# A transformer layer with expert retrieval: where the last gate's weights are loaded, and by which queue

## The chip, the cores and the metric

One Trainium2 chip; the program runs on all 8 cores, each of which computes 64 of the 512 tokens and shares nothing with the others while it runs. The metric is the device time in microseconds (us) of the slowest core. TensorE is PE in the views, VectorE is DVE, ScalarE is ACT, GpSimd is POOL and SyncE is SP.

## What is computed

The last sub-layer, cut to what matters here. Everything is float32, D is 1024.

```python
# c: (1, 1024); w_mod: (1024, 6 * 1024)
sh1, sc1, gt1, sh2, sc2, gt2 = split(silu(c) @ w_mod + b_mod, 6)
...
hx2 = modulate(rms_norm(x, g_pre2), sh2, sc2)
q = hx2 @ w_pq                      # 8 heads, two halves of 128 each
i1, i2 = top 16 of q_half @ k1, k2  # per head; 16 best of the 256 sums
y = sum over the chosen experts of softmax weight * gelu(u_exp[i] . hx2) * v_exp[i]
x = x + gt2 * rms_norm(y, g_post2)
```

The change deals with `gt2`, one vector of 1024 numbers that is a product of `silu(c)` with a 1024 x 1024 part of `w_mod`: 4 MB of weights that nothing needs before the last line.

## The kernel before, in words

All weights stream from HBM in tiles of 128 partitions, mostly 1 MB (128 rows of 8 KB). `LOADS` is the order in which SP issues them, `USED` the order in which PE reads them; a tile goes to one of 12 slots of `raw` (early ones also to the ring `uv`), and SP waits for `piece_used`, a count of the tiles that PE is done with, before it loads over an old one. So SP's queue (q1 in the views) is a stream that runs as far ahead as free slots allow.

The experts are gathered in 64 slots, numbered 0 to 63 (`SLOTS`). Token t of a core lies on partitions t and t+64, which share the heads, so slot n fetches one expert for each of 128 (token, head) rows: 128 rows of 8 KB, 1 MB. POOL issues these as indirect DMAs (line 371, queue q0) into a ring of 8 buffers (`N_UV`); gather n waits until slot n-8 is used. For slot n DVE takes the dot product (line 1234), ACT the gelu (919), DVE makes a diagonal matrix of the weights (1241), and PE adds two products of 512 columns to bank 6 (720), after which `uv_used` rises and POOL may issue again. The first gather waits for the indices of the first eight experts, the end of a long chain through pq0, the scores and DVE (`idx_first`). PE and ACT also do the projections pq2 and pq3 between slots, at the slots of `PRODUCT_AT`.

The gate's 4 MB lie in five tiles: `gt2` 0, 1 and 2 hold two row blocks k of 128 rows each (k = 0 to 5), `gt2` 3 and 4 one each (k = 6, 7; 0.5 MB). SP issues 0 and 1 between pq1 and pq2, before any gather. PE multiplies them at slot 38 (`GATE_AT`), after it has put the vector `g_post2` and the bias into PSUM (`spread`, `spread_rows`, line 440). The tiles 2, 3 and 4 (`late`) SP issues once gather 62 has landed, and PE multiplies them after slot 63 (`wide`, line 413), with the sum of squares of y (`y_sums`, line 730) after the first two products. Then DVE multiplies y by the gate (1262), scales and adds x (1263) for all 512 columns, and SP and ACT store 64 partitions each (335, 931). After the slots of `UNREAD` (57 to 62) PE does two products that nobody reads (line 724).

Of the kernel before, what the change touches and what calls it, by code (L numbers as in the profile page):

```python
# [18 lines left out]
ALU = mybir.AluOpType  # L19
# [27 lines left out]
CH = 512  # L47
# [17 lines left out]
C_BMOD, C_C, C_PRE1, C_GQ, C_GKV, C_SGU, C_END = 0, 16, 32, 40, 42, 43, 51  # L65
# [2 lines left out]
ROW_OF = {"mod8": 2, "mod9": 3, "mod4": 4, "mod5": 5, "mod6": 6, "mod7": 7, "gt2": 8, "g_pre2": 10, "g_post1": 12, "g_post2": 14}  # L68
ROWS = 16
# [45 lines left out]
SLOT_OF, LOAD_OF, BEFORE, LAST_IN = places()  # L115
# [14 lines left out]
def layer(nc, inp, out):  # L130
    with ExitStack() as top:
        sems = {}

        def sem(name):
            if name not in sems:
                sems[name] = top.enter_context(nc.semaphore(name))
            return sems[name]
# [18 lines left out]
        uv = over("uv", "uv_ring", 0, [P, N_UV, 2 * D])  # L156
# [41 lines left out]
        ident = sb("ident", [P, P])  # L198
# [12 lines left out]
        silu_c = sb("silu_c", [P, KD, COLS])  # L211
        rows_in = sb("rows_in", [P, CH])
# [41 lines left out]
        def st(n, i=1):  # L254
            return stat[:, n:n + i]
# [15 lines left out]

        def piece_loaded(eng, c, h):
            i = PIECE_AT[c, h]
            eng.wait_ge(w_in[SLOT_OF[i]], 16 * LOAD_OF[i])

        def loaded(c, h):
            r = SLOT_OF[PIECE_AT[c, h]]
            return raw[:, r, :] if r < N_RAW else uv[:, r - N_RAW, :]

        def proj_done(eng, c):  # L280

            eng.wait_ge(piece_used, PIECE_AT[c, parts(c) - 1] + 1)

        def stack_taken(eng, c):

            i = PROJ.index(c)
            eng.wait_ge(stack_read[i % 2], i // 2 + 1)
# [20 lines left out]
        @block.sync  # L308
        def _(sp):
            sp.dma_start(vecs[:, :], inp["vecs"]).then_inc(sem("vecs_in"), 16)  # L310
            for c, h in LOADS:
                i = PIECE_AT[c, h]
                if (c, h) == late[0]:

                    sp.wait_ge(uv_in[(SLOTS - 2) % N_UV], 16 * ((SLOTS - 2) // N_UV + 1))
                if BEFORE[i] is not None:

                    sp.wait_ge(piece_used, BEFORE[i] + 1)
                elif SLOT_OF[i] == N_RAW + 3:

                    sp.wait_ge(sem("kv_full"), NKT)
                src = inp[c][h] if c != "gt2" or h < 3 else inp[c][3][:, (h - 3) * D:(h - 2) * D]
# [11 lines left out]
            sp.wait_ge(sem("out_done"), 1)  # L334
            sp.dma_start(out[:, 0:CH], y_out[0:OWN, :]).then_inc(sem("stored"), 16)
            sp.wait_ge(sem("stored"), 16)

        @block.gpsimd
        def _(pool):
# [21 lines left out]
            for n in range(SLOTS):  # L361
# [7 lines left out]
                else:  # L369
                    pool.wait_ge(sem("uv_used"), n - N_UV + 1)  # L370
                nc.gpsimd.indirect_dma_start(out=uv[:, n % N_UV, :], out_offset=None, in_=inp["experts"],  # L371
                                             in_offset=bass.IndirectOffsetOnAxis(ap=idx[:, n:n + 1], axis=0)).then_inc(uv_in[n % N_UV], 16)

        @block.tensor
        def _(pe):
            def stack_free(c):
# [20 lines left out]
                    turn(between)  # L397
                half(c, 1, tokens, OWN)

            def wide(c, quarters, tokens, between=None):  # L400

                b = PROJ.index(c) % 2
                for q in quarters:
                    if q == 0:
                        stack_free(c)
                        if c in ROW_OF:
                            spread_rows(c, b, stop=False)
                    piece_loaded(pe, c, q)
                    w = loaded(c, q).rearrange("p (k n) -> p k n", k=2)
                    ks = range(2 * q, 2 * q + 2) if c != "gt2" or q < 3 else [q + 3]  # L410
                    for k in ks:
                        for h in range(2):
                            last = nc.tensor.matmul(half_rows(h, b), tokens[:, k, 0:OWN] if c != "gt2" else tokens[:, k, 0:1].to_broadcast([P, OWN]), w[:, k - ks[0], h * CH:(h + 1) * CH], start=k == 0 and c not in ROW_OF, stop=k == KD - 1)  # L413
                        if between and k == 2 * quarters[0]:
                            between()
# [291 lines left out]
            for n in range(SLOTS):  # L707
                if n in PRODUCT_AT:
                    proj(f"pq{PRODUCT_AT[n]}", h2T)
                if n - TURN_AFTER in PRODUCT_AT:  # L710
                    turn(f"pq{PRODUCT_AT[n - TURN_AFTER]}")
                if n - SCORE_AFTER in PRODUCT_AT:
                    scored(PRODUCT_AT[n - SCORE_AFTER])
                if n == GATE_AT:
                    spread("g_post2")
                    wide("gt2", (0, 1), silu_c)

                pe.wait_ge(sem("diag_set"), n + 1)
                for h in range(2):
                    last = nc.tensor.matmul(half_rows(h, 6), diag[:, n % 8, :], uv[:, n % N_UV, D + h * CH:D + (h + 1) * CH], start=n == 0, stop=n == SLOTS - 1)  # L720
                last.then_inc(sem("uv_used"), 1)
                if n in UNREAD:
                    for h in range(2):
                        nc.tensor.matmul(half_rows(h, 7), ones[:, 0:OWN], x_nat[:, :], start=True, stop=True)
# [620 lines left out]
```

## Time and profile before

| what | us |
|---|---|
| median of 3 runs (428.81 to 430.53) | 428.88 |
| the profiled execution, device time | 428.64 |
| its span, on core 4, the slowest | 426.7 |
| spans of the eight cores | 421.7 to 426.7 |

The profile shows core 4 of one execution. The span runs from its first to its last instruction; 1.9 us of the device time lie outside it. Three of the columns matter most here: the granted clock of PE (PEclk, 1.00 is 2.4 GHz and 0.50 is 1.2 GHz), the mean busy share of the core's 16 DMA engines, and the GB/s that they moved. A share is a mean over 16 engines, so that 0.06 is one of them.

### The profile page before, as it was taken

How to read it: one execution, taken by the hardware profiler on the slowest of the kernel's cores; microseconds unless marked ns; L12 is line 12 of the kernel's file. 1: busy time of each engine (PE TensorE's matmuls, PEld its weight loads, DVE VectorE, ACT ScalarE, POOL GpSimd, SP SyncE). 2: the span in 40 equal slices, each digit the busy share in tenths (PEclk: the TensorE clock that was granted, in tenths of full speed). 3: DMA queues.
4: the chain of work that ended last, by engine and by line, in shares of the span. 5: the costliest groups of instructions: out<-in, count | busy, mean ns of one | idle time of the engine just before them, and what ended most of it. 6: DMA issues, size and time to landing. Idle time of an engine off the chain costs nothing.

```text
span 426.7 us, 3580 instructions; the slowest of 8 cores (421.7 to 426.7 us)
## 1 busy us (share of the span) xinstructions
PE 313.3 (73%) x1266; PEld 116.5 (27%) x1266; DVE 186.0 (44%) x451; ACT 77.7 (18%) x182; POOL 86.0 (20%) x77
## 2 busy tenths in 40 slices
PE   1769899999999995868119656776565794666875
PEld 0258666633344221223102210221011120010211
DVE  0074634222330121034459568644885354444551
ACT  1023214151341100012302210300030000000020
POOL 1030000000000000001503543434434424443100
PEclk9999999999999998789657675865556578555597
DMA  8999999999999999999999999999999999999963
GB/s 222 335 340 342 319 342 336 339 323 351 344 329 348 343 344 339 326 344 341 334 351 343 342 341 323 340 338 333 334 346 345 334 305 333 339 340 341 346 188 109
DMA packets 20452, 138.82 MB, mean 325 GB/s; under 512 B 2561, under 2 KB 3009, under 8 KB 4306
## 3 DMA queue, kind: packets, MB, share of 16 engines
q1 hardware_dynamic: 10992, 71.28, 49.8%
q0 software_dynamic: 9216, 67.11, 46.1%
q8 instruction: 10, 0.16, 0.2%
q10 hardware_dynamic: 226, 0.20, 0.1%
q14 instruction: 8, 0.07, 0.1%
HBM read 138.32 MB, written 0.26 MB: 325 GB/s over the span
## 4 chain that ended last, share of the span: by engine, by line
DMA 48%; PE 39%; DVE 6%; issue 4%; ACT 1%; SPq 0%; POOL 0%; DVEq 0%; ACTq 0%; POOLq 0%
DMA uv<-in_experts,idx 37%; PE PS L413 10%; PE PS L389 7%; DMA raw<-in_o 7%; PE PS L720 4%; PE PS L482 4%; DMA raw<-in_mod 3%; DMA raw<-in_gt 2%; PE PS L600 2%; PE PS L599 2%; PE PS L460 1%; PE PS L440 1%; PE PS L641 1%; DVE wkv L299 1%; PE PS L530 1%
## 5 line engine op out<-in xcount | busy, mean ns | idle before, releaser
L720 PE MATMUL PS<-uv,diag 128*64 128x512 f32 x256 | 104.3, 914 | 76.9 <-DVE diag L1241 76.8
L371 POOL DMA_INDIRECT uv<-in_experts,idx x64 | 80.5, 1257 | 262.3 <-DVE idx L1144 147.9
L1234 DVE SCALAR_TENSOR_TENSOR uv<-uv,h2n 128x1024 f32<-128x1024 f32 x64 | 78.5, 1227 | 80.9 <-DMA uv<-in_experts,idx 80.5
L720 PEld LDWEIGHTS PS<-uv,diag 128*64 128x64 f32 x256 | 17.7, 180 | 154.1 <-DVE diag L1241 133.0
L919 ACT ACTIVATE dots<-dots 128x1 f32<-128x1 f32 x64 | 12.9, 202 | 170.8 <-DVE uv L1234 170.6
L389 PE MATMUL PS<-raw,silu_c 128*32 128x512 f32 x160 | 23.5, 691 | 14.3 <-DMA raw<-in_mod 14.3
L1241 DVE TENSOR_SCALAR diag<-stacked_i,dots,gate_w 128x64 f32<-128x64 f32 x64 | 20.0, 312 | 3.2 <-ACT dots L919 3.2
L482 PE MATMUL PS<-wkv,xT_all 128*128 128x192 f32 x96 | 18.4, 351 | 3.2 <-DVE wkv L299 3.2
L389 PE MATMUL PS<-raw,h2T 128*64 128x512 f32 x64 | 18.7, 735 | 0.8 <-ACTq L762 0.8
L482 PEld LDWEIGHTS PS<-wkv,xT_all 128*128 128x128 f32 x96 | 17.0, 206 | 6.5 <-DMA xT_all<-in_xT_all 4.8
L413 PE MATMUL PS<-raw,hT 128*64 128x512 f32 x72 | 16.5, 598 | 0.0
L1086 DVE TENSOR_TENSOR stk<-PS,rows_in 128x512 f32<-128x512 f32 x6 | 4.1, 691 | 19.6 <-PE PS L389 19.5
L413 PE MATMUL PS<-raw,silu_c 128*64 128x512 f32 x32 | 10.8, 835 | 2.1 <-DMA raw<-in_gt 2.1
L1040 DVE TENSOR_REDUCE top_s<-PS 128x1 f32<-128x768 f32 x4 | 3.8, 958 | 17.8 <-PE PS L600 17.8
L969 DVE TENSOR_REDUCE ssum<-sq 128x128 f32<-128x1024 f32 x6 | 11.3, 1907 | 0.6 <-ACT sq L778 0.4
L389 PE MATMUL PS<-raw,hT 128*128 128x512 f32 x24 | 11.1, 605 | 0.0
L389 PEld LDWEIGHTS PS<-raw,silu_c 128*32 128x32 f32 x160 | 4.0, 115 | 25.2 <-issue 18.7
L943 DVE TENSOR_TENSOR modT<-PS,vecs 128x8 f32<-128x8 f32 x4 | 0.7, 164 | 22.1 <-PE PS L460 22.1
L389 PEld LDWEIGHTS PS<-raw,h2T 128*64 128x64 f32 x64 | 5.6, 174 | 13.5 <-issue 12.4
L748 ACT COPY stk<-PS 128x512 f32<-128x512 f32 x8 | 4.7, 586 | 25.0 <-PE PS L389 25.0
L1114 DVE TENSOR_TENSOR spare<-PS,gt_nat 128x512 f32<-128x512 f32 x1 | 0.7, 692 | 16.4 <-ACT squares_out L870 16.4
L299 POOL TENSOR_TENSOR wkv<-raw,a 128x768 f32<-128x768 f32 x2 | 3.6, 1820 | 20.8 <-DVEq L960 20.8
(249 smaller groups left out, 342.5 us busy)
## 6 DMA issues: line engine op xcount, KB each, us to landing
raw<-in_mod SPq DMA_DIRECT2D x20, 1024.0 KB, 21.3
raw<-in_pq SPq DMA_DIRECT2D x8, 1024.0 KB, 34.7
raw<-in_ga SPq DMA_DIRECT2D x4, 1024.0 KB, 23.8
xT_all<-in_xT_all SPq DMA_DIRECT2D x3, 1024.0 KB, 29.9
raw<-in_v SPq DMA_DIRECT2D x3, 1024.0 KB, 18.8
raw<-in_u SPq DMA_DIRECT2D x3, 1024.0 KB, 17.6
raw<-in_pa SPq DMA_DIRECT2D x3, 1024.0 KB, 21.4
raw<-in_o SPq DMA_DIRECT2D x3, 1024.0 KB, 27.5
```

Of the source, the lines that this page charges most:

```text
L299: return engine.tensor_tensor(wkv[:, v, rows, :], w, a1[:, rows, v:v + 1].to_broadcast([P, HALF, KV]), ALU.mult)
L371: nc.gpsimd.indirect_dma_start(out=uv[:, n % N_UV, :], out_offset=None, in_=inp["experts"], in_offset=bass.IndirectOffsetOnAxis(ap=idx[:, ...
L389: last = nc.tensor.matmul(stack_bank(c)[rows, :], columns[:, k, 0:width], w[:, k - h * HALF, :], start=k < groups, stop=k >= KD - groups)
L413: last = nc.tensor.matmul(half_rows(h, b), tokens[:, k, 0:OWN] if c != "gt2" else tokens[:, k, 0:1].to_broadcast([P, OWN]), w[:, k - ks[0] ...
L482: last = nc.tensor.matmul(kv_bank(t // 2)[:, t % 2, :], xT_all[:, t // 2, k, t % 2 * P:(t % 2 + 1) * P], wkv[:, int(t >= NXT), k, :], star ...
L599: nc.tensor.matmul(PS[:, b + n, 0:k1 - k0], q, ckvT[:, k0:k1], start=True, stop=False)
L600: last = nc.tensor.matmul(PS[:, b + n, 0:k1 - k0], qr, krT[0:ROPE, k0:k1], start=False, stop=True)
L720: last = nc.tensor.matmul(half_rows(h, 6), diag[:, n % 8, :], uv[:, n % N_UV, D + h * CH:D + (h + 1) * CH], start=n == 0, stop=n == SLOTS - 1)
L919: nc.scalar.activation(dots[:, n:n + 1], dots[:, n:n + 1], ACT.Gelu_apprx_tanh).then_inc(sem("acts_set"), 1)
L969: nc.vector.tensor_reduce(ssum[:, t * P:(t + 1) * P], sq[t % 2][:, :, :].rearrange("p k t -> p t k"), AX.X, ALU.add).then_inc(sem("ssum_se ...
L1234: nc.vector.scalar_tensor_tensor(out=u, in0=u, scalar=1.0, in1=h2n[:, :], op0=ALU.mult, op1=ALU.mult, accum_out=dots[:, n:n + 1]).then_inc ...
L1241: nc.vector.tensor_scalar(diag[:, n % 8, :], stacked_i[:, :], dots[:, n:n + 1], gate_w[:, n:n + 1], ALU.mult, ALU.mult).then_inc(sem("diag ...
```

## The change

1. `gt2` 0 and 1 leave their place ahead of pq2. SP issues them last: tile 0 when gather 38 has landed, tile 1 when gather 46 has, each in two DMAs, of 120 rows and of 8 rows. PE multiplies them at slot 54 in place of 38.
2. The second half, in four tiles now, is issued by POOL right behind gather 63, on the gathers' own queue. Nothing of it waits for a landing.
3. The last row block (k = 7) is split by columns: tile 4 holds columns 0 to 255 and tile 5 columns 256 to 511 of each half. The gate is added up in two banks of 256 columns (`gate`), twice as many products of half the width; DVE's last two operations and the stores are in two halves too, and the first half runs when tile 4 is used.
4. `y_sums` stands ahead of all late products, and the unread products follow slot 63 too.

```diff
+FEW = 120
+GATE_SENT = {0: 38, 1: 46}
+COL = CH // 2
...
-GATE_AT = 38
-UNREAD = range(SLOTS - 7, SLOTS - 1)
+GATE_AT = 54
+UNREAD = range(SLOTS - 7, SLOTS)
...
-LOADS[LOADS.index(("pq2", 0)):LOADS.index(("pq2", 0))] = [("gt2", 0), ("gt2", 1)]
-LOADS += late
+LOADS += [("gt2", 0), ("gt2", 1)] + late
...
@@ sync
-                if (c, h) == late[0]:
-                    sp.wait_ge(uv_in[(SLOTS - 2) % N_UV], 16 * ((SLOTS - 2) // N_UV + 1))
+                if (c, h) in late:
+                    break
+                if c == "gt2":
+                    n = GATE_SENT[h]
+                    sp.wait_ge(uv_in[n % N_UV], 16 * (n // N_UV + 1))
+                    sp.wait_ge(piece_used, BEFORE[i] + 1)
+                    for rows in (slice(0, FEW), slice(FEW, P)):
+                        sp.dma_start(loaded(c, h)[rows, :], inp[c][h][rows, :]).then_inc(sem(f"gate_in{h}"), 16)
+                    continue
...
+            for n in range(2):
+                sp.wait_ge(sem("out_done"), n + 1)
+                sp.dma_start(out[:, n * COL:(n + 1) * COL], y_out[0:OWN, n * COL:(n + 1) * COL]).then_inc(sem("stored"), 16)
@@ gpsimd, behind the 64 gathers
+            for c, h in late:
+                i = PIECE_AT[c, h]
+                a, b = GATE_COLS[h]
+                pool.wait_ge(piece_used, BEFORE[i] + 1)
+                pool.dma_start(loaded(c, h)[:, 0:b - a], inp[c][min(h, 3)][:, a:b]).then_inc(sem(f"gate_in{h}"), 16)
@@ tensor
+            def gate(q):
+                if q == 0:
+                    stack_free("gt2")
+                    stack_taken(pe, "pq3")
+                    for n in range(2):
+                        for h in range(2):
+                            nc.tensor.matmul(gate_half(h, n), ident[0:ROWS, ROW_OF["gt2"] + h:ROW_OF["gt2"] + h + 1].to_broadcast([ROWS, OWN]), rows_in[0:ROWS, n * COL:(n + 1) * COL], start=True, stop=False)
+                piece_loaded(pe, "gt2", q)
+                for k in (range(2 * q, 2 * q + 2) if q < 3 else (6,) if q == 3 else (7,)):
+                    for n in range(2) if q < 4 else (q - 4,):
+                        for h in range(2):
+                            at = k % 2 * D + h * CH + n * COL if q < 4 else h * COL
+                            last = nc.tensor.matmul(gate_half(h, n), silu_c[:, k, 0:1].to_broadcast([P, OWN]), loaded("gt2", q)[:, at:at + COL], start=False, stop=k == KD - 1)
+                last.then_inc(piece_used, 1)
...
-                    wide("gt2", (0, 1), silu_c)
+                    gate(0)
+                    gate(1)
...
-            wide("gt2", range(2, 5), silu_c, between=y_sums)
+            y_sums()
+            for q in range(2, 6):
+                gate(q)
@@ vector
-            proj_done(dve, "gt2")
-            chain(nc.vector.tensor_tensor(z[:, :], stack_bank("gt2"), z[:, :], ALU.mult))
-            nc.vector.scalar_tensor_tensor(out=y_out[:, :], in0=z[:, :], scalar=st(S_YR), in1=x1_nat[:, :], op0=ALU.mult, op1=ALU.add).then_inc(sem("out_done"), 1)
+            for n in range(2):
+                mine = slice(n * COL, (n + 1) * COL)
+                dve.wait_ge(piece_used, PIECE_AT["gt2", 4 + n] + 1)
+                chain(nc.vector.tensor_tensor(z[:, mine], gate_bank(n), z[:, mine], ALU.mult))
+                nc.vector.scalar_tensor_tensor(out=y_out[:, mine], in0=z[:, mine], scalar=st(S_YR), in1=x1_nat[:, mine], op0=ALU.mult, op1=ALU.add).then_inc(sem("out_done"), 1)
```

SP's last issues, before the change and then with it (`in_gt` is the gate's weights in HBM, `in_pq` those of the queries):

```order
L323 DMA raw<-in_pq 128x2048 x4
L323 DMA raw<-in_gt 128x2048 x2
L323 DMA raw<-in_pq 128x2048 x4
L323 DMA raw<-in_gt 128x2048
L323 DMA raw<-in_gt 128x1024 x2
L335 DMA out<-y_out 64x512
```

```order
L340 DMA raw<-in_pq 128x2048 x8
L331 DMA raw<-in_gt 120x2048
L331 DMA raw<-in_gt 8x2048
L331 DMA raw<-in_gt 120x2048
L331 DMA raw<-in_gt 8x2048
L353 DMA out<-y_out 64x256 x2
```

Two tiles of the gate no longer stand between the two groups of pq, and the three late ones are gone from SP. POOL has them behind its 64 gathers, in the changed kernel:

```order
L389 DMA uv<-in_experts,idx 128x2048 x64
L397 DMA raw<-in_gt 128x2048
L397 DMA raw<-in_gt 128x1024
L397 DMA raw<-in_gt 128x512 x2
```

Here they need no wait beyond those of gather 63. PE from slot 24 to its end, before the change (two products of a slot are L720, the gate is L413, the unread products are L724):

```order
L720 MATMUL PS<-uv,diag 64x512 x30
L440 MATMUL PS<-rows_in,ident 64x512 x4
L413 MATMUL PS<-raw,silu_c 64x512 x8
L720 MATMUL PS<-uv,diag 64x512 x40
L724 MATMUL PS<-x_nat,ones 64x512 x2
...
L720 MATMUL PS<-uv,diag 64x512 x2
L413 MATMUL PS<-raw,silu_c 64x512 x2
L730 MATMUL PS<-stat,stacked_i 64x1 x2
L413 MATMUL PS<-raw,silu_c 64x512 x6
```

and with it (slots L760, bias L448, gate L454, unread L764):

```order
L760 MATMUL PS<-uv,diag 64x512 x62
L479 MATMUL PS<-rows_in,ident 64x512 x2
L448 MATMUL PS<-rows_in,ident 64x256 x4
L454 MATMUL PS<-raw,silu_c 64x256 x16
L760 MATMUL PS<-uv,diag 64x512 x8
L764 MATMUL PS<-x_nat,ones 64x512 x2
...
L764 MATMUL PS<-x_nat,ones 64x512 x2
L770 MATMUL PS<-stat,stacked_i 64x1 x2
L454 MATMUL PS<-raw,silu_c 64x256 x16
```

The first half of the gate has moved 16 slots later on PE, the sums stand ahead of the second half, and each half of the gate is 16 products of 256 columns in place of 8 of 512.

## Rows read from the trace of the kernel before

**Rows 1.** The page: share of DMA engines in 40 slices of the span, then all queues.

```profile
DMA  8999999999999999999999999999999999999963
q1 hardware_dynamic: 10992, 71.28, 49.8%
q0 software_dynamic: 9216, 67.11, 46.1%
```

**Rows 2.** Chain that ended last, 396 to 427 us: start us, us, what.

```profile
391.65 17.34 DMA uv<-in_experts,idx
...
409.00 7.45 DMA raw<-in_gt
```

**Rows 3.** Windows: us, then busy time of each engine, PEclk, DMA share, GB/s.

```profile
206.00:340.00 134.00, 79.94 (x212) 19.09 (x214) 85.52 (x242) 20.37 (x58) 53.75 (x42) 0.60 0.99 339
345.00:350.00 5.00, 5.00 (x24) 1.66 (x22) 2.82 (x6) 0.41 (x2) 0.94 (x1) 0.90 0.94 326
350.00:355.00 5.00, 2.37 (x11) 0.34 (x6) 2.83 (x6) 0.30 (x2) 3.84 (x4) 1.00 0.87 285
407.50:411.25 3.75, 2.97 (x16) 0.77 (x14) 1.86 (x4) 0.30 (x2) 0.00 (x0) 1.00 0.10 44
409.00:411.00 2.00, 1.22 (x8) 0.26 (x6) 1.55 (x3) 0.20 (x1) 0.00 (x0) 1.00 0.06 25
413.50:416.25 2.75, 0.95 (x4) 0.07 (x4) 0.69 (x1) 1.66 (x4) 0.00 (x0) 1.00 0.95 179
416.25:418.50 2.25, 2.00 (x12) 0.84 (x14) 0.16 (x1) 0.26 (x1) 0.00 (x0) 0.81 0.94 373
```

**Rows 4.** DMA queues in the window 0 to 206: packets, MB, share.

```profile
q1 hardware_dynamic: 10355, 68.21, 98.4%
q0 software_dynamic: 5, 0.04, 0.1%
```

**Rows 5.** DMA queues in the window 204 to 206.

```profile
q0 software_dynamic: 5, 0.04, 7.7%
```

**Rows 6.** Timeline of POOL: start us, us, engine, line; the idle time before it, its releaser.

```profile
201.06 1.14 POOL L371 DMA_INDIRECT uv<-in_experts,idx  x1 [147.90 <-DVE idx L1144]
...
349.00 0.94 POOL L371 DMA_INDIRECT uv<-in_experts,idx  x1 [8.41 <-PE PS L720]
...
391.65 1.27 POOL L371 DMA_INDIRECT uv<-in_experts,idx  x1 [1.74 <-PE PS L720]
394.66 1.27 POOL L371 DMA_INDIRECT uv<-in_experts,idx  x1 [1.74 <-PE PS L720]
```

**Rows 7.** The gathers' instructions, all 64: from issue to landing.

```profile
DMA to landing us min/median/max: 10.9/17.9/28.2
```

**Rows 8.** Timeline, 346 to 347 us: weight loads of successive products of 512 columns, full clock.

```profile
346.40 0.14 PEld L413 LDWEIGHTS PS<-raw,silu_c 128*64 128x64 f32 x2 [0.29 <-issue]
346.83 0.14 PEld L413 LDWEIGHTS PS<-raw,silu_c 128*64 128x64 f32 x2 [0.29 <-issue]
```

**Rows 9.** Timeline from the landing of gather 63 to the end.

```profile
411.50 1.23 DVE L1234 SCALAR_TENSOR_TENSOR uv<-uv,h2n 128x1024 f32<-128x1024 f32 x1 [0.66 <-DMA uv<-in_experts,idx]
413.37 1.08 PE L720 MATMUL PS<-uv,diag 128*64 128x512 f32 x4 [0.55 <-DVE diag L1241]
414.99 0.19 ACT L927 ACTIVATION_READ_ACCUMULATOR y_sq<-PS 128x1 f32 x1
417.41 0.23 PE L730 MATMUL PS<-stat,stacked_i 128*64 128x1 f32 x4
417.50 4.47 PE L413 MATMUL PS<-raw,silu_c 128*64 128x512 f32 x12
419.09 0.24 PEld L413 LDWEIGHTS PS<-raw,silu_c 128*64 128x64 f32 x2 [0.61 <-issue]
419.94 0.24 PEld L413 LDWEIGHTS PS<-raw,silu_c 128*64 128x64 f32 x2 [0.61 <-issue]
422.08 0.69 DVE L1262 TENSOR_TENSOR z<-PS,z 128x512 f32<-128x512 f32 x1 [3.87 <-PE PS L413]
422.81 0.75 DVE L1263 SCALAR_TENSOR_TENSOR y_out<-z,stat,x_nat 128x512 f32<-128x512 f32 x1
423.59 0.52 SPq L335 DMA_DIRECT2D out<-y_out  x1
```

**Rows 10.** Span and mean granted clock of two other cores.

```profile
core 0: 425.3 us, clock 0.811
...
core 5: 423.7 us, clock 0.811
```

More of the change, by code:

```diff
@@ L74 @@
 WIDE = ("u", "ga", "gb", "pa", "pb", "o")
-parts = lambda c: 1 if c in ("uk", "uv") else 4 if c in WIDE else 5 if c == "gt2" else 2
+parts = lambda c: 1 if c in ("uk", "uv") else 4 if c in WIDE else 6 if c == "gt2" else 2
 pieces = lambda *chunks: [(c, h) for c in chunks for h in range(parts(c))]
-late = [("gt2", h) for h in range(2, 5)]
+late = [("gt2", h) for h in range(2, 6)]
+GATE_COLS = {0: (0, 2 * D), 1: (0, 2 * D), 2: (0, 2 * D), 3: (0, D), 4: (D, D + CH), 5: (D + CH, 2 * D)}
 USED = pieces(*ORDER[:ORDER.index("mod7")]) + [("mod7", 0)] + pieces("o") + [("mod7", 1)] + pieces("pq0", "pq1", "pq2", "pq3", "gt2")
@@ L273, in piece_loaded @@
             i = PIECE_AT[c, h]
-            eng.wait_ge(w_in[SLOT_OF[i]], 16 * LOAD_OF[i])
+            if c == "gt2":
+                eng.wait_ge(sem(f"gate_in{h}"), 32 if h < 2 else 16)
+            else:
+                eng.wait_ge(w_in[SLOT_OF[i]], 16 * LOAD_OF[i])
         def loaded(c, h):
@@ L301, in layer @@
         half_rows = lambda h, b: PS[h * OWN:(h + 1) * OWN, b, :]
+        gate_bank = lambda n: bank((PROJ.index("gt2") + n) % 2)[:, 0:COL]
+        gate_half = lambda h, n: gate_bank(n)[h * OWN:(h + 1) * OWN, :]
         folded = lambda ap: ap.rearrange("p (n h t) -> p h n t", n=4, h=2)
@@ L312, in _ @@
                 i = PIECE_AT[c, h]
-                if (c, h) == late[0]:
-                    sp.wait_ge(uv_in[(SLOTS - 2) % N_UV], 16 * ((SLOTS - 2) // N_UV + 1))
+                if (c, h) in late:
+                    break
+                if c == "gt2":
+                    n = GATE_SENT[h]
[4 more added lines that the diff above has]
+                    continue
                 if BEFORE[i] is not None:
@@ L321, in _ @@
                     sp.wait_ge(sem("kv_full"), NKT)
-                src = inp[c][h] if c != "gt2" or h < 3 else inp[c][3][:, (h - 3) * D:(h - 2) * D]
+                src = inp[c][h]
                 sp.dma_start(loaded(c, h)[:, 0:src.shape[1]], src).then_inc(w_in[SLOT_OF[i]], 16)
@@ L332, in _ @@
                     sp.dma_start(rows_in[0:ROWS, :], inp["rows"]).then_inc(sem("rows_in"), 16)
-            sp.wait_ge(sem("out_done"), 1)
-            sp.dma_start(out[:, 0:CH], y_out[0:OWN, :]).then_inc(sem("stored"), 16)
-            sp.wait_ge(sem("stored"), 16)
+            for n in range(2):
+                sp.wait_ge(sem("out_done"), n + 1)
+                sp.dma_start(out[:, n * COL:(n + 1) * COL], y_out[0:OWN, n * COL:(n + 1) * COL]).then_inc(sem("stored"), 16)
+            sp.wait_ge(sem("stored"), 32)
         @block.gpsimd
@@ L398, in proj, with wide @@
                 half(c, 1, tokens, OWN)
-            def wide(c, quarters, tokens, between=None):
+            def wide(c, quarters, tokens):
                 b = PROJ.index(c) % 2
@@ L405, in wide @@
                         stack_free(c)
-                        if c in ROW_OF:
-                            spread_rows(c, b, stop=False)
                     piece_loaded(pe, c, q)
                     w = loaded(c, q).rearrange("p (k n) -> p k n", k=2)
-                    ks = range(2 * q, 2 * q + 2) if c != "gt2" or q < 3 else [q + 3]
+                    ks = range(2 * q, 2 * q + 2)
                     for k in ks:
                         for h in range(2):
-                            last = nc.tensor.matmul(half_rows(h, b), tokens[:, k, 0:OWN] if c != "gt2" else tokens[:, k, 0:1].to_broadcast([P, OWN]), w[:, k - ks[0], h * CH:(h + 1) * CH], start=k == 0 and c not in ROW_OF, stop=k == KD - 1)
-                        if between and k == 2 * quarters[0]:
-                            between()
+                            last = nc.tensor.matmul(half_rows(h, b), tokens[:, k, 0:OWN], w[:, k - ks[0], h * CH:(h + 1) * CH], start=k == 0, stop=k == KD - 1)
                     last.then_inc(piece_used, 1)
+            def gate(q):
[12 more added lines that the diff above has]
+                last.then_inc(piece_used, 1)
             def mod(c, between=None):
@@ L929, in _ @@
             root(st(S_YR), PS[:, 4, 0:1], D, "y_root")
-            act.wait_ge(sem("out_done"), 1)
-            act.dma_start(out[:, CH:D], y_out[OWN:P, :]).then_inc(sem("stored_act"), 16)
-            act.wait_ge(sem("stored_act"), 16)
+            for n in range(2):
+                act.wait_ge(sem("out_done"), n + 1)
+                act.dma_start(out[:, CH + n * COL:CH + (n + 1) * COL], y_out[OWN:P, n * COL:(n + 1) * COL]).then_inc(sem("stored_act"), 16)
+            act.wait_ge(sem("stored_act"), 32)
         @block.vector
@@ L1260, in _ @@
             chain(nc.vector.reciprocal(st(S_YR), st(S_YR)))
-            proj_done(dve, "gt2")
-            chain(nc.vector.tensor_tensor(z[:, :], stack_bank("gt2"), z[:, :], ALU.mult))
-            nc.vector.scalar_tensor_tensor(out=y_out[:, :], in0=z[:, :], scalar=st(S_YR), in1=x1_nat[:, :], op0=ALU.mult, op1=ALU.add).then_inc(sem("out_done"), 1)
+            for n in range(2):
+                mine = slice(n * COL, (n + 1) * COL)
+                dve.wait_ge(piece_used, PIECE_AT["gt2", 4 + n] + 1)
+                chain(nc.vector.tensor_tensor(z[:, mine], gate_bank(n), z[:, mine], ALU.mult))
+                nc.vector.scalar_tensor_tensor(out=y_out[:, mine], in0=z[:, mine], scalar=st(S_YR), in1=x1_nat[:, mine], op0=ALU.mult, op1=ALU.add).then_inc(sem("out_done"), 1)
 def rope_tables(order):
@@ L1307 @@
         shared[name] = np.ascontiguousarray(w.reshape(4, 2, P, D).transpose(0, 2, 1, 3).reshape(4, P, 2 * D))
+    shared["gt2"][3, :, D:] = shared["gt2"][3, :, D:].reshape(P, 2, 2, COL).transpose(0, 2, 1, 3).reshape(P, D)
     shared["latent"] = in_pieces(w_in[:, OFF_Q:OFF_GA])
```

## The prediction

> **What bounds the kernel now.** I read the page first. In its 40 slices the DMA engines stand at 9 tenths in all but the first and the last two, and the two queues, SP's q1 with 71.28 MB and POOL's q0 with 67.11 MB, share the whole [rows 1]. From 206 to 340 us they deliver 339 GB/s at a share of 0.99 [rows 3]. So it is a kernel of bytes: the change moves the same bytes, and an order of loads can win only where the engines now stand idle, and lose only where it makes them idle anew.
>
> The chain that ended last shows where to look: it goes through gather 62, issued at 391.65, to its landing at 409.00, from there through a gate tile for 7.45 us, and then through PE [rows 2]. The windows tell what the DMA engines do in between: from 407.50 to 411.25 they are busy at 0.10, and from 409 to 411 at 0.06, which is one engine of the 16, 25 GB/s [rows 3]. Fifteen are done with the gathers some 3.7 us ahead of the last one, and SP's next loads are waiting for a landing. That is **the closing hole**, and the late tiles' own pace is uneven behind it: 179 GB/s from 413.50 to 416.25, then 373 [rows 3].
>
> **Part 1, the closing hole.** POOL now issues the late 2.10 MB right behind gather 63, whose issue starts at 394.66 and takes 1.27 us [rows 6]. At some 1.3 us each all four are issued by about 402, and the engines pass from gathers to gate without a stop. Worth: 3.75 x (1 - 44/339) = 3.3 us of the stream. The bounds are 0 (if the one slow engine decides anyway) and 3.3 + 2.75 x (1 - 179/339) = 4.6 (if the slow stretch goes too). I take 3.3, since nothing tells me what makes that stretch slow.
>
> **Part 2, the opening hole.** The same 2.10 MB are taken from q1 ahead of the gathers, and here the engines may fall idle. By 206 us q1 has moved 68.21 MB [rows 4], out of 71.28 less 2.10 late and 0.13 stored, 69.05. So 0.84 MB are left, some 2.5 us of the stream. The chain that yields the first indices does not use gt2 and starts POOL at 201.06 as before [rows 6]; the first packets of q0 are five in 204 to 206 [rows 5]. Without the 2.10 MB, worth 6.2 us, q1 is dry at about 202.3. At most the hole is 205.8 - 202.3 = 3.5 us; at least 0, if a descriptor finds idle engines sooner, for in the trace of before it arrives behind a full q1. I take 3.0, near the upper end, which is the only row there is.
> The Trainium skill ("DMA: Bandwidth & Descriptors", Specifications) gives a first-byte latency of about 1 us for the software path. By it q0 would begin at about 202.1 and this hole would be nearly nothing; the trace shows no q0 packet before 204, 2.9 us after the instruction's start, under load, and no row shows it idle. By the page the sum below would be some 2 to 3 us better.
>
> **Part 3, slots 38, 46 and 54.** Two tiles enter among the gathers on a queue of their own: 6.2 us of the stream, the same that was taken out ahead, so no change in the sum; every gather behind them lands later by what the ones before landed sooner. PE's block for bias and gate moves from 38 to 54. There it held POOL for 8.41 us [rows 6], and the stream lost (5 x 13 + 5 x 54)/339 = 1.0 us [rows 3]. At 54 gathers 55 to 61 are in flight, the same number as 39 to 45 before: 1.0 us again, moved and not added. Queued behind the block are slot 54's products, `uv_used` 55 and 56, so POOL with gathers 62, 63 and the four tiles. Lower bound 0; the upper one is in a rival.
>
> **Part 4, the tail.** Gather 63: the stream reaches it 3.0 later for most engines, at 407.5 + 3.0 = 410.5, while the slow engine ends at about 411.1 in either kernel. DVE starts slot 63 at 411.5 as now [rows 9]. From there:
> - to the end of slot 63 on PE, 413.37 + 1.08: 2.95 [rows 9];
> - unread products 0.86, over ACT's squares, which end at 415.18; then the sums, 0.23 [rows 9]. PE is free at about 415.6;
> - 16 products of 256 columns are the columns of 8 of 512. One of 512 takes 0.43 at full clock [rows 8] and 0.85 at half [rows 9]. At full clock 8 x 0.43 = 3.4, and 0.2 of latency: 419.2. The last tile lands at 418.5 + 3.0 - 3.3 = 418.2, with two products behind it 418.7: PE bounds, by little;
> - DVE on 256 columns, half of 0.69 and 0.75 and a gap, 0.8: 420.1; the other half lay beside PE;
> - from the store's issue at 423.59 to the end of the span, 426.7, is 3.1 [rows 9]: 423.2.
>
> So core 4 gains 3.5 us. In the run shown, of the 5.4 us from 416.50 on, PE did six of its eight gate products at half clock. Cores that finished earlier, such as 5 at 423.7 [rows 10], have less to gain, about 2; core 0, at 425.3, had 0.8 less idle time to win. The slowest of eight then stands near 424.2: **2.5 us less** than 426.7. The profiled execution took 428.64, the median is 428.88, so I carry it over unchanged: 426.3 us, 0.6% faster. About 0.5% is what a measurement of this kernel can tell from none.
>
> **Rivals.**
> *Two holes.* The opening hole is the full 3.5 and the block at 54 costs more than at 38, since only two gathers are left to catch up: gather 62 is issued at about 399.5 in place of 391.65, and the quickest landing of any was 10.9 us after issue [rows 7], so 410.4, then 63 one gather (3.1) later, 413.5. With 0.5 for the opening: 414.0 + 3.8 + 0.3 + 3.6 + 0.9 + 3.1 = 425.7, core 4 gains 1.0, and the time is 427.9. For it: the low rate of 285 GB/s behind slot 38 [rows 3]. Against: the gathers there were back at once.
> *The slow engine is spared.* 120 rows cannot be dealt evenly to 16 engines at 8 rows each, but can to 15. If the one left out is the straggler of [rows 3], it is rid of 16 rows of 8 KB; at 25 GB/s that is 0.33 each, 5.2 us, more than its lag of 3.7. Then gather 63 lands with the others, and if the opening hole is 1.2 rather than 3.0, DVE starts at 409.1. The last tile lands at 416.4, PE ends at 416.9, the span at 420.9 on core 4 and some 4 to 5 less on the slowest: 424.2. Against: nothing shows that the straggler is the one left out, and a straggler may be slow because of the gathers' own queue.
> The Trainium skill ("DMA: Bandwidth & Descriptors", Why a DMA increments its semaphore by 16 and not by 1) says that a DMA is dealt to the largest number of engines up to 16 that divides its rows, the lowest-numbered ones; by that 120 rows go to 15 engines and miss the highest, and the same page (Latency and other measured facts) calls engines 7 and 15 usually slower. By both the spared engine would be a slow one; no row here numbers the engines.
> *Slower: PE is at half clock from slot 63 to the end.* Core 4 fell to 0.81 in 416.25 to 418.50 after little work [rows 3]. Now PE bounds, so this costs: slot 63 0.9, unread products and the wait for them 0.85, the gate 3.4, in all 5.2 in place of a gain of 3.5. It decides from about two thirds of that stretch at half clock. Core 4 ends at 428.4, the time is 430.5. Against: with the unread products behind slot 63 PE is idle for at most 0.3 us there, and it stood at 1.00 up to 416.25 after the same filling [rows 3].
> *The change does not do what it says*: POOL's plain DMAs overtake or wait for more than the gathers. The rows of the order leave only satisfied waits; I give it no chance of its own.
>
> **How the numbers follow.** Forecast 0.47, two holes 0.24, slow engine spared 0.17, half clock 0.12. The forecast's own range, by its bounds (hole 1.5 to 3.5, block 0 to 2), is 425.0 to 427.6. For 8 in 10 I reach from the spared engine's 424.2, a little under it, to the half clock's 430.5, nearly: 423.5 to 430.2. Faster by over 0.5% (under 426.7): 0.31 of the forecast, all of the spared engine, 0.02 of the two holes, 0.50. Slower by over 0.5% (over 431.0): 0.05 of the half clock and 0.03 of what is not listed, 0.08. Within: 0.42.
>
> **What would show it.** Part 1: no window of low share between the gathers and the gate's last tile, and the last landing near 418 on core 4. Part 2: q1 dry at about 202.3 and a low share until q0 starts; had it no hole, my 3.0 is wrong. Part 3: POOL's long wait at gather 62 with a dip like that of 345 to 355. Part 4: PE at 1.00 to the end, the gate's late products in one run of 3.4 us that begins 4.1 after slot 63's dot product does. Wrong altogether would be a low DMA share in the middle of the gathers, or a late tile that PE waits for by more than 1 us.

## The result, and the profile after

| what | before | after |
|---|---|---|
| median of 6 runs each, us | 428.73 (428.09 to 430.53) | 433.34 (432.91 to 437.22) |
| span of the slowest core in the profile, us | 426.7 | 431.7 |
| spans of the eight cores, us | 421.7 to 426.7 | 425.7 to 431.7 |

The changed kernel is slower: ratio 1.0123, 95% interval 1.0095 to 1.0151, some 5 us. The prediction said 426.3 us and a range up to 430.2. Every ratio here and below is to the kernel before, run at the same time on the same chip, without the executions in which a die at a lower clock took over 1% longer; milder ones, in which two neighbouring cores stood below 0.77, are still in the ratios of e5, e7, e8 and e12, and for these the times without them are given too.

The page of after (core 5), share of the DMA engines and GB/s in 40 slices of the span, then the two queues:

```profile
DMA  7999999999999999998999999999999999999992
GB/s 205 324 343 331 332 339 338 336 336 345 337 342 342 333 346 321 344 337 285 296 321 347 349 338 347 339 346 332 306 342 341 241 354 317 264 348 334 334 349 99
q1 hardware_dynamic: 10654, 69.18, 48.4%
q0 software_dynamic: 9664, 69.21, 48.1%
```

The share reads as before [rows 1]: the engines are busy to the end, and the last slices no longer fall away. Read by the share alone the change has done what it was to do. The line below tells the rest: three dips, one at the start of the gathers (285 and 296) and two at slots 38 and 46 (241, 264), and in the last two the share is 9. The windows of after, core 5, with the columns of [rows 3]:

```profile
202.00:206.00 4.00, 2.85 (x18) 1.55 (x15) 3.75 (x20) 2.00 (x4) 3.00 (x3) 1.00 0.49 152
206.00:222.00 16.00, 5.21 (x16) 1.52 (x16) 12.27 (x45) 3.60 (x8) 6.28 (x8) 0.54 1.00 312
222.00:334.00 112.00, 74.53 (x198) 17.21 (x196) 74.31 (x203) 18.47 (x54) 48.58 (x37) 0.62 0.99 338
334.00:344.00 10.00, 3.95 (x8) 0.59 (x8) 1.91 (x6) 0.41 (x2) 2.86 (x3) 0.50 1.02 241
344.00:350.00 6.00, 2.24 (x6) 0.56 (x8) 2.92 (x6) 0.41 (x2) 0.03 (x1) 0.50 1.00 386
350.00:364.00 14.00, 8.63 (x20) 1.12 (x18) 5.90 (x12) 0.81 (x4) 5.88 (x5) 0.62 1.00 321
364.00:376.00 12.00, 3.95 (x8) 0.59 (x8) 2.95 (x6) 0.41 (x2) 2.81 (x3) 0.50 1.02 244
376.00:380.00 4.00, 1.18 (x4) 0.29 (x4) 1.66 (x4) 0.20 (x1) 0.00 (x0) 0.50 1.02 420
380.00:422.00 42.00, 34.06 (x128) 10.28 (x126) 21.17 (x43) 3.73 (x16) 13.16 (x12) 0.70 0.98 339
```

Two kinds of loss stand here. In 202 to 206 the share is 0.49: engines are idle. In 334 to 344 and 364 to 376 it is 1.02 at 241 and 244 GB/s: the engines are busy and slow. SP's timeline puts the two tiles there:

```profile
330.03 31.44 SPq L331 DMA_DIRECT2D raw<-in_gt  x4
```

The first tile's two DMAs are issued at 330.0 and the second's at 360.5, and each slow stretch begins 3.5 to 4 us behind its tile's issue. Against the usual 339 GB/s the stretches cost, in us of the stream: 10 x (1 - 241/339) = 2.9, less 6 x (386/339 - 1) = 0.8 regained, 14 x (1 - 321/339) = 0.7, 12 x (1 - 244/339) = 3.4, less 4 x (420/339 - 1) = 1.0: **5.2 us**, the size of the whole result. The queues tell what is slow. After, window 334 to 344; then a kernel of the experiments (e1) that loads the same tiles there, each in one DMA, same window (packets, MB, share of 16 engines):

```profile
q0 software_dynamic: 191, 1.36, 59.9%
q1 hardware_dynamic: 146, 1.04, 41.9%
```

```profile
q0 software_dynamic: 340, 2.47, 74.3%
q1 hardware_dynamic: 131, 0.94, 26.0%
```

Ten us of 16 engines are 160 us, so the mean time of one packet is share x 160 us / packets. After: 0.50 us on q0, 0.46 on q1. In e1: 0.35 and 0.32. So it is not only the tile's own packets that take longer; the gathers' do too. The chain that ended last, after, core 5:

```profile
399.44 6.44 PE PS L454 x32
...
407.02 0.94 POOL uv L389
...
408.23 11.84 DMA uv<-in_experts,idx
...
421.97 1.08 PE PS L760 x4
423.05 0.86 PE PS L764 x4
423.90 0.21 PE PS L770 x4
424.12 3.10 PE PS L454 x28
...
427.31 0.43 DVE z L1307
```

The chain goes through PE's block at slot 54 and gather 62 (issued at 407.02) to gather 63 (issued at 408.23) and its dot product, and then through PE to the end. No late tile stands in it, where before one stood in it for 7.45 us [rows 2]. The tail's timeline:

```profile
420.09 1.23 DVE L1277 SCALAR_TENSOR_TENSOR uv<-uv,h2n 128x1024 f32<-128x1024 f32 x1 [0.84 <-DMA uv<-in_experts,idx]
423.97 3.65 PE L454 MATMUL PS<-raw,silu_c 128*64 128x256 f32 x32
427.31 0.42 DVE L1307 TENSOR_TENSOR z<-PS,z 128x256 f32<-128x256 f32 x1 [2.54 <-PE PS L454]
428.28 1.32 SPq L353 DMA_DIRECT2D out<-y_out  x2
```

From the start of slot 63's dot product to the end of the span it is 431.7 - 420.09 = 11.6 us here and 11.6 or 11.7 on all eight cores; before it was 12.3 to 15.3. So the tail is won, by all that the change does there together. But that dot product starts at 418.35 in place of 410.3 (medians of the eight cores, from their timelines), 8 us later, and this takes more than the tail gives.

### The profile page after: what moved, and what is told of

It is laid out like the page before. It is cut to its first block, busy times and chain, and to the rows that moved or that the text cites. A ratio compares the mean times of both kernels' runs of the same rounds, so it can differ in the third digit from the quotient of the medians.

```text
span 431.7 us, 3669 instructions; the slowest of 8 cores (425.7 to 431.7 us)
## 1 busy us (share of the span) xinstructions
PE 315.4 (73%) x1306; PEld 120.3 (28%) x1306; DVE 186.4 (43%) x453; ACT 77.8 (18%) x182; POOL 88.1 (20%) x81
## 4 chain that ended last, share of the span: by engine, by line
DMA 45%; PE 40%; DVE 6%; issue 5%; POOL 2%; ACT 1%; SPq 0%; DVEq 0%; ACTq 0%
DMA uv<-in_experts,idx 35%; PE PS L414 9%; PE PS L436 7%; DMA raw<-in_o 7%; PE PS L760 4%; PE PS L521 4%; DMA raw<-in_mod 3%; PE PS L454 2%; POOL uv L389 2%; PE PS L639 2%; PE PS L638 2%; PE PS L499 1%; PE PS L680 1%; DVE wkv L305 1%; PE PS L479 1%
## 5 line engine op out<-in xcount | busy, mean ns | idle before, releaser
L760 PE MATMUL PS<-uv,diag 128*64 128x512 f32 x256 | 104.5, 916 | 82.3 <-DVE diag L1284 82.3
L760 PEld LDWEIGHTS PS<-uv,diag 128*64 128x64 f32 x256 | 17.8, 181 | 159.4 <-DVE diag L1284 144.2
L414 PE MATMUL PS<-raw,silu_c 128*32 128x512 f32 x160 | 24.4, 714 | 15.8 <-DMA raw<-in_mod 15.8
L414 PE MATMUL PS<-raw,h2T 128*64 128x512 f32 x64 | 20.2, 783 | 0.8 <-ACTq L804 0.8
L454 PE MATMUL PS<-raw,silu_c 128*64 128x256 f32 x64 | 10.2, 488 | 0.0
```

The costliest lines, as they stand in the source:

```text
L414: last = nc.tensor.matmul(stack_bank(c)[rows, :], columns[:, k, 0:width], w[:, k - h * HALF, :], start=k < groups, stop=k >= KD - groups)
L454: last = nc.tensor.matmul(gate_half(h, n), silu_c[:, k, 0:1].to_broadcast([P, OWN]), loaded("gt2", q)[:, at:at + COL], start=False, stop=k ...
```

## The experiments

After the result the theory was: what costs is the split of each tile in 120 and 8 rows, which slows all packets while it runs. Its rivals: any SP load beside the gathers does it, whatever its shape; the two loads are innocent and the opening hole and the block at 54 cost it all.

**e1, each tile in one DMA.**

```diff
-                    for rows in (slice(0, FEW), slice(FEW, P)):
-                        sp.dma_start(loaded(c, h)[rows, :], inp[c][h][rows, :]).then_inc(sem(f"gate_in{h}"), 16)
+                    sp.dma_start(loaded(c, h), inp[c][h]).then_inc(sem(f"gate_in{h}"), 16)
```

> The changed kernel with each of the two tiles sent at slots 38 and 46 as one DMA of 128 rows in place of 120 and 8. Theory S (the split is what slows the engines: in the changed kernel they move 241 and 244 GB/s for 10 and 12 us while these tiles are under way, at a share of 1.02, where 339 is usual): both stretches go back to about 339 GB/s, worth 5 us of stream (2.9 + 3.4 lost, 1.8 regained right behind them at 386 and 420 GB/s, 0.7 more at 321), time 428.5. Rival Q (any transfer of SP's queue among the gathers slows both queues): the same stretches at about 240 GB/s, time 433.4 as the changed kernel.

Measured: 427.12 us, ratio 1.0004 (0.9986 to 1.0022). This one edit gives the whole 1.2% back; theory and rival had said 428.5 and 433.4. Its windows, core 2:

```profile
202.00:206.00 4.00, 2.86 (x19) 1.27 (x13) 3.76 (x20) 1.97 (x3) 2.62 (x3) 1.00 0.54 158
206.00:222.00 16.00, 6.34 (x20) 2.01 (x22) 13.29 (x49) 4.06 (x9) 8.29 (x8) 0.57 1.00 317
334.00:344.00 10.00, 4.45 (x10) 0.89 (x12) 3.19 (x9) 0.61 (x3) 2.71 (x3) 0.50 1.00 341
364.00:376.00 12.00, 5.93 (x12) 0.89 (x12) 4.92 (x10) 0.61 (x3) 3.34 (x3) 0.50 0.99 343
```

Both slow stretches are gone, at the same place and with the same bytes; the opening hole stands. Slot 63's dot product starts at 412.05 (median of cores), 6.3 earlier than in after.

**e2, both tiles back ahead of pq2**, one DMA each; the rest as in the change.

```diff
-GATE_SENT = {0: 38, 1: 46}
+GATE_SENT = {}
...
-LOADS += [("gt2", 0), ("gt2", 1)] + late
+LOADS[LOADS.index(("pq2", 0)):LOADS.index(("pq2", 0))] = [("gt2", 0), ("gt2", 1)]
+LOADS += [] + late
```

> The changed kernel with both tiles back in their old place ahead of pq2, each one DMA of 128 rows; PE still takes them at slot 54; POOL's late tiles and the columns stay. Theory S and rival Q both: no slow stretch at 334 to 376, and no opening hole (202 to 206 at about 340 GB/s in place of 152), so both losses are gone: 433.4 less 5 less 3.5, and this is below the kernel before by what the tail brings, 2.5 by the prediction: 425 to 426. If the late half or the block at 54 is what costs, it stays above 428.9.

**e3, as e2, and the gate at slot 38 again** (`GATE_AT = 38`), which leaves the late half's part of the change alone.

> As the one with both tiles ahead, but PE takes them at slot 38 as in the kernel before, so that against the kernel before only POOL's late tiles, the columns, the sums' place and one more pair of unread products differ. Theory (the block costs the same 1 us of stream wherever it stands): equal to it within 0.3%. Rival (near the end there is no time to catch up): this one is 1 to 3 us faster than it.

**e4, tile 0 ahead, tile 1 at slot 46**, both in one DMA (`GATE_SENT = {1: 46}`).

> The changed kernel with tile 0 ahead of pq2 and tile 1 at slot 46, both of 128 rows. Theory S: no slow stretch; the opening hole is all but filled (0.84 MB were left, 1.05 are taken): at most 0.6 us of hole, time 425.5 to 426.5. Rival Q: one slow stretch of some 11 us at 240 GB/s, costing 2.5, and 0.6 of hole: 428 to 429.

Measured: e2 0.9960 (0.9935 to 0.9984), e3 0.9979 (0.9954 to 1.0003), e4 427.65 and 424.59 us in two runs with no ratio, where before had 426.05 to 428.65. Windows of e2, core 2:

```profile
202.00:206.00 4.00, 1.76 (x12) 1.43 (x12) 3.65 (x15) 1.96 (x4) 3.09 (x4) 1.00 0.97 348
206.00:222.00 16.00, 1.74 (x4) 0.33 (x4) 6.01 (x25) 2.06 (x4) 3.28 (x4) 0.55 1.00 338
```

With the tiles ahead there is no opening hole, and one tile suffices for that: e4 moves 334 GB/s in 202 to 206. Nor has e4 a slow stretch behind slot 46, 332 GB/s in 364 to 376. Against 339, e1's hole costs 4 x (1 - 158/339) + 16 x (1 - 317/339) = 3.2 us of the stream. In time e1 and e2 differ by 0.44%, 1.9 us, and slot 63 starts only 0.45 us apart (412.05 and 411.6); the two intervals together leave 0.3%, 1.3 us, on either side, so the hole is worth 0.6 to 3.2 us, and no run narrows that. The block at 54 (e2) or at 38 (e3) makes no difference that these runs can tell, as expected.

Then the split itself was varied. This and all that follows ran on another chip. With e5 to e8 the kernel before had a median of 434.17 there, and with e9 to e12 one of 427.94; why it differs is not known, so times are compared within each group only.

**e5, three DMAs, of 112, 8 and 8 rows; e6, two of 64; e7, the tiles ahead of pq2 but in 120 and 8 rows** (the rest of e7 is e2, so that these two differ in the cut alone).

```diff
-                    for rows in (slice(0, FEW), slice(FEW, P)):
+                    for rows in (slice(0, 112), slice(112, 120), slice(120, 128)):
```

```diff
-                    for rows in (slice(0, FEW), slice(FEW, P)):
+                    for rows in (slice(0, 64), slice(64, 128)):
```

> The changed kernel with each of the two tiles as 112, 8 and 8 rows in place of 120 and 8. The two kinds of short DMA are told apart: 112 rows can be dealt to 16 engines at 7 each, the 8-row ones stay and are doubled. Theory S15 (only the DMA of 120 rows, which cannot be dealt to 16 engines, is slow): the stretches behind slots 38 and 46 go at some 340 GB/s, time near 427. Rival S8 (the 8-row DMAs are what slows): stretches at 240 GB/s or below, time 433 or more. Rival SP (any shape but 128 rows places rows on engines in a way that they get in each other's way): slow as well, whatever the count of DMAs; the next kernel tells it from S8.

> The changed kernel with each of the two tiles as two DMAs of 64 rows. S15: 340 GB/s in the stretches, time near 427. S8: the same, since there is no 8-row DMA. Rival SP: slow again, 240 GB/s, 433.

> Both tiles ahead of pq2, as in e2_ahead, but still in 120 and 8 rows, so that they meet a queue of SP's own loads and no gathers. If the split slows by itself, the 10 us in which these 2.1 MB move (some 175 to 190 us) show about 240 GB/s, the first index comes no later, but q1 is not dry by 206 us and gather 63 comes 3 to 5 us later: 430. If it takes the gathers' queue beside it to be slow: no stretch below 320 GB/s and 426.7 as e2_ahead.

Measured: e5 438.02, ratio 1.0072 (1.0017 to 1.0127); e6 437.44 in its profiled run, no ratio; e7 1.0066 (1.0022 to 1.0109). Without the milder executions before took 431.75 to 434.17 (13, median 432.97), e5 436.83 to 438.08 (6, median 437.8) and e7 436.21 to 439.39 (5, median 436.9): 1.1% and 0.9% more, the size of the change's own 1.2%. Windows of e5, core 4, ahead of the stretch and in it:

```profile
328.00:338.00 10.00, 5.92 (x12) 0.89 (x12) 4.74 (x10) 0.61 (x3) 4.79 (x4) 0.50 0.97 334
338.00:348.00 10.00, 3.95 (x8) 0.59 (x8) 1.90 (x6) 0.41 (x2) 2.89 (x3) 0.50 1.01 248
```

of e6, core 0:

```profile
338.00:348.00 10.00, 3.95 (x8) 0.59 (x8) 2.37 (x6) 0.41 (x2) 1.53 (x3) 0.50 1.00 241
```

of e7, core 4:

```profile
176.00:188.00 12.00, 8.17 (x43) 2.46 (x40) 3.15 (x6) 1.93 (x6) 0.00 (x0) 0.92 0.99 335
191.00:205.00 14.00, 12.05 (x50) 4.54 (x51) 3.34 (x20) 2.37 (x5) 0.00 (x0) 0.81 1.03 231
```

and of the kernel before, core 4, in that same stretch:

```profile
191.00:205.00 14.00, 11.69 (x58) 5.23 (x54) 7.25 (x40) 3.98 (x7) 3.03 (x4) 0.95 1.00 339
```

By the ratios, which are of two chips, e7 stands 1.1% above e2. All three ways to cut a tile by rows give 231 to 248 GB/s at a share of 1.00 to 1.03. e5 rules out that only the DMA of 120 rows is slow, and e6 that it is a rest of 8 rows. e7 rules out that it takes the gathers: SP issues its cut tiles from 162.1 to 176.4, the loads of pq around them land 33.9 to 38.8 us after their issue, and in 191 to 205 q0 has moved nothing on this core, while SP's own loads run at 231. The stretch comes some 15 us later than was expected.

**e9, two DMAs of all 128 rows and half the columns** at slots 38 and 46: two transfers per tile without a cut by rows.

```diff
-                    for rows in (slice(0, FEW), slice(FEW, P)):
-                        sp.dma_start(loaded(c, h)[rows, :], inp[c][h][rows, :]).then_inc(sem(f"gate_in{h}"), 16)
+                    for cols in (slice(0, D), slice(D, 2 * D)):
+                        sp.dma_start(loaded(c, h)[:, cols], inp[c][h][:, cols]).then_inc(sem(f"gate_in{h}"), 16)
```

> The changed kernel with each of the two tiles in two DMAs of all 128 rows and half the columns (1024, 4 KB a row) in place of 120 and 8 rows. Theory (rows fewer than 128 put the engines in each other's way; neither the count of DMAs nor their size matters): the stretches behind slots 38 and 46 go at about 340 GB/s, the time is that of e1_whole, the kernel before plus or minus 0.3%. Rival (two short DMAs in a row from SP's queue slow the engines, whatever their shape): 240 GB/s again and 1% slower than before.

Measured: 1.0039 (1.0015 to 1.0063). Windows of e9, core 1:

```profile
332.00:336.00 4.00, 2.08 (x6) 0.29 (x4) 1.56 (x4) 0.20 (x1) 1.88 (x2) 0.50 1.04 375
336.00:340.00 4.00, 1.97 (x4) 0.29 (x4) 1.11 (x3) 0.20 (x1) 1.04 (x2) 0.50 0.98 285
340.00:344.00 4.00, 1.87 (x4) 0.30 (x4) 1.46 (x3) 0.20 (x1) 0.36 (x1) 0.50 1.01 303
```

No stretch stays near 240: windows of 285 and 303 remain right behind one of 375, and over 332 to 348 the rate is 330. So the count of DMAs is not what makes the deep dip. The ratio is 0.35% above e1's, with the two intervals leaving 0.3% on either side and another chip between them; whether rows of 4 KB cost anything is therefore open.

**e8, the kernel before with its three late tiles issued by POOL behind gather 63**, nothing else.

```diff
-                if (c, h) == late[0]:
-
-                    sp.wait_ge(uv_in[(SLOTS - 2) % N_UV], 16 * ((SLOTS - 2) // N_UV + 1))
+                if (c, h) in late:
+                    break
...
+            for c, h in late:
+                pool.wait_ge(piece_used, BEFORE[PIECE_AT[c, h]] + 1)
+                src = inp[c][h] if h < 3 else inp[c][3][:, (h - 3) * D:(h - 2) * D]
+                pool.dma_start(loaded(c, h)[:, 0:src.shape[1]], src).then_inc(sem(f"gate_in{h}"), 16)
```

> The kernel before with one part of the change alone: its three late tiles are issued by POOL behind gather 63, no columns, no other slot. The prediction's part 1 gives 3.3 us of stream and PE products that no longer wait 5 us for a tile. My present theory (the late tiles take bandwidth from the last engine that still gathers, so DVE starts slot 63 at 411 or later in place of 410.3, the median of the cores, and the tail from there is about 12.0 long in place of 12.3 to 15.3): about 1.5 us faster than before, 0.3 to 0.5%. Rival (the closing hole's 3.3 us come in full): 3 us faster, 0.7%.

**e11, e3 once more; e12, e3 with one wait ahead of POOL's late tiles, for gather 62's landing; e10, the kernel before, for one more profile of it.**

```diff
+            pool.wait_ge(uv_in[(SLOTS - 2) % N_UV], 16 * ((SLOTS - 2) // N_UV + 1))
             for c, h in late:
```

> e3_ahead38 once more, beside the next one: both early tiles ahead of pq2 and taken at slot 38, late tiles on POOL's queue right behind gather 63. Theory: DVE starts slot 63 about 0.6 us later than in the kernel before on the same chip, because the late tiles of the faster engines run beside the last engine's gathers, and the tail from there is 11.6 to 11.7 us on every core; 0.3% faster than before.

> e3_ahead38 with one wait more: POOL issues the four late tiles only once gather 62 has landed, as SP did in the kernel before; their queue, their columns and everything else stay. It isolates the closing hole. Theory (closing it moves gather 63 later by 0.5 to 1 us and saves the rest): slot 63 begins 0.6 earlier than in e11_ahead38, the first late tile lands some 8 us after it is issued, PE waits for it, the tail from slot 63 is 12.5 to 14 us, and the time is 0.3 to 0.6% above e11_ahead38. Rival (the gain of e3 is that of the columns and the sums' place, not of the queue): no difference between the two.

> The kernel before, unchanged, for one look on the chip that the next two run on: DVE starts slot 63 at some median over the cores, and the tail from there takes 12.3 to 15.3 us, as in its profile; the reading that the two others are held against.

Measured: e8 0.9964 (0.9908 to 1.0019), e11 0.9959 (0.9925 to 0.9992), e12 1.0034 (0.9980 to 1.0089); e10 was one execution, of 432.88 us, and its time is not used. Without the milder executions e8 took 431.67 to 433.39 (4, median 432.5) where before took 431.75 to 434.17: alone, the move of the late tiles to POOL brings nothing that can be told, where 0.3 to 0.5% was expected. In the same way e12 took 425.87 to 426.65 (3), e11 425.10 to 427.10 (8) and before 426.24 to 428.90 (16). So e12's ratio above 1 comes from the milder executions and not from the wait.

e12 was built to price the closing hole, and its wait does bring it back. Core 1, 409 to 413, in e12 and then in e11, where nothing waits:

```profile
409.00:413.00 4.00, 2.82 (x14) 0.49 (x9) 2.99 (x6) 0.61 (x3) 2.20 (x4) 1.00 0.62 160
```

```profile
409.00:413.00 4.00, 1.94 (x8) 0.48 (x8) 2.32 (x6) 0.76 (x3) 0.00 (x0) 1.00 0.93 261
```

Yet on cores 0 to 3, whose mean clocks are 0.79 to 0.81 in both profiles, slot 63 starts at 409.85 in e12 and at 410.8 in e11 (medians of the four), the tails are 11.6 to 12.0 and 11.6 to 11.8 (the longest of e12 is 13.3, on core 4), and the spans have medians of 421.6 and 422.5. The expectation was right on the earlier start; its tail of 12.5 to 14 us and its 0.3 to 0.6% more in time did not come. Its rival fits better: no gain is seen from the queue, and what e3 gains would lie in the columns, the place of the sums and the added unread products. These were never run alone, and three executions and one profile can't exclude an effect of 0.2%.

e2, e3 and e11, which have neither the opening hole nor the split, stand 0.2 to 0.4% under before, with the upper end of the interval near or below 1: the late half's part of the change as a whole is worth some 0.3%, 1.3 us. Why the closing hole gave no more is to be seen in windows of two other cores of the kernel before, core 0 and then core 1:

```profile
409.00:411.00 2.00, 1.39 (x8) 0.48 (x8) 1.13 (x2) 0.20 (x1) 0.00 (x0) 1.00 0.41 119
```

```profile
409.00:411.00 2.00, 1.71 (x8) 0.29 (x4) 1.34 (x3) 0.32 (x2) 0.00 (x0) 1.00 0.99 414
```

and in e3, core 3, where it is closed:

```profile
405.00:409.00 4.00, 3.05 (x14) 0.63 (x10) 1.66 (x4) 0.20 (x1) 0.00 (x0) 1.00 0.95 311
409.00:413.00 4.00, 2.03 (x10) 0.48 (x8) 2.68 (x5) 0.37 (x2) 0.00 (x0) 1.00 0.95 278
413.00:417.00 4.00, 3.56 (x28) 1.68 (x30) 1.17 (x3) 2.47 (x6) 0.00 (x0) 1.00 0.50 200
```

Core 4 of before had the hole at 0.06 [rows 3]; core 0 had it at 0.41 and core 1 not at all. And in e3 the engines are busy through 413, but slot 63's dot product starts at 410.95 in the median, 0.65 later than before, while the tail behind it is 11.6 to 11.9 in place of 12.3 to 15.3. The span of the median core falls from 424.05 to 422.55.

The best version found is e2 or e3: the late half as in the change, the early half left ahead of pq2. e2 and the repeat of e3 are 0.4% faster than the kernel before, and so, by the product of two ratios, 1.6% faster than the changed one.

## Why the prediction was wrong

- **Part 3 is the step that failed.** "Two tiles enter among the gathers on a queue of their own: 6.2 us of the stream, the same that was taken out ahead, so no change in the sum." The bytes do cost the same, when a tile is one DMA (e1: 341 and 343 GB/s). Cut in 120 and 8 rows, each slows every packet on both queues for 10 to 12 us: 5.2 us that no term held. The prediction looked at the split only as a possible gain, in the rival of the spared engine. Forecast and result lie 7.0 us apart, so this is the larger part and not all: e1, the change without the cut, should have gained 2.5 us by the rest of the sum and gained nothing (1.0004), for which see part 1.
- That rival was wrong in its sign: e1, whose tiles go in one DMA each, is 1.2% faster than the change. Whether 15 engines carried the 120 rows no row here tells. The runs show that tiles of 128 rows keep 339 to 343 GB/s and tiles cut at 64, 112 or 120 rows fall to 231 to 248. The Trainium skill ("DMA: Bandwidth & Descriptors", The descriptor swizzle) says that in a transfer to 128 partitions each engine writes to one port of the memory, with the even ports at partitions 0 to 63, and refers for other shapes to the count of engines that divides the rows. By that 16 engines would share the 8 ports of 64 rows, and in the other cuts two engines could meet at one port. The trace agrees with it as far as it goes: long packets on both queues, at a full share. Ports don't stand in the trace; that they are the cause is argued, not shown.
- **Part 1**, the closing hole, was closed, but 3.3 us was one core's: shares of 0.06, 0.41 and 0.99 on cores 4, 0 and 1. The prediction reduced it for the other cores by a guess (2.5 for 3.5). By its terms e2, which has no opening hole, should have gained 2.5 + 3.0 = 5.5 us; it gained 0.4%, 1.7. Part 1 was mis-sized most: closing the hole brought nothing that e12 or e8 can tell, where 3.3 us were taken. Slot 63 starts 0.65 later in e3 than before, and about 0.9 earlier again where the late tiles wait (e12 against e11), which fits that the late tiles take bandwidth from the last gathers.
- **Part 2**, the opening hole: right as a hole. The share in 202 to 206 is 0.49, and the stream loses 3.2 us (e1) where 3.0 was taken. In time it is worth 0.6 to 3.2 us. It too differs by core, which the prediction, with one core's rows, did not see: where the first gather is issued at 202.5 and 202.8 (cores 5 and 6) the share in 202 to 206 is 0.49 and 0.25, and where it is issued at 200.1 and 200.3 (cores 2 and 4) it is 0.96 and 0.95. On core 5 the first packet of q0 came in 204.5 to 205, at most 2.5 us after the instruction's start, and on core 2 in 201 to 202, at most 1.9, both less than the 2.9 or more that the prediction read off under load.
- **The block at 54**: POOL waits 9.25 us there, after 8.41 at slot 38 before [rows 6], and e2 and e3 don't differ. Moved and not added, as said.
- **Part 4**: from slot 63's dot product to the end 11.7 was predicted and 11.6 to 11.7 measured on all cores; PE bounds it, in one run of 3.65 us for 3.4. The granted clock stayed at 1.00 on every core of after until these products ended, so the half-clock rival fell. In the rows of before, four of the eight gate products ran at half clock and not six, with weight loads 0.85 apart from 418.24 on; no term of the sum uses it.
- **Two holes**: gather 62 is on the chain as that rival said, issued at 407.02 in place of 399.5, because all before it was late. That lateness is the two slow stretches: e2, with its block at 54 too, issues gather 62 at 398.44 on its slowest core, and is faster than before.
- The last part of the prediction named the sign to look for, a low DMA share in the middle of the gathers. It came as a low rate at a full share, and only the GB/s line shows it.

## What to carry to other kernels

Load a tile of 128 partitions with one DMA: here a cut by rows, at 64, 112 or 120, slowed every transfer beside it, and for two tiles it cost 1.2% of the time. Read the GB/s beside the share: a low share is idle engines and asks for earlier issues, a full share at a low rate is slow packets and asks what shape is in flight. Before a hole is priced on the slowest core, look at it on three others; and when it is closed, put it back alone, since other parts of the same change can be what won.

## What the runs showed of the hardware

- A load cut by rows slows packets of other queues and of other tiles: the mean packet took 0.50 us on the gathers' queue in place of 0.35 (334 to 344, after against e1). In e7 it is one queue alone, 231 GB/s in place of 339.
- Right behind a slow stretch in after the engines move 386 to 420 GB/s for 4 to 6 us, above the 339 of the steady stream. Why the steady stream stays at 339 was not tried.
- With the two tiles gone from SP's queue ahead of the gathers, the first dot product starts at 210.0 in after and at 213.15 before (medians of the eight cores), 3.1 us earlier from the same first issue at about 201. It bought nothing at the end: e1 has it at 209.3 and e2 at 212.5, and their slot 63 starts at 412.05 and 411.6.
